# The end of a two-block transformer kernel: result tiles scaled and turned inside the last down projection, the root applied per token

## What was changed

Each result tile of the last down projection, once added to x, is multiplied by its channels' gain into one of two tiles `gained` (ScalarE for tiles 0 to 6, VectorE for tile 7). Behind the product of the next tile TensorE turns it with four transposes into one of two PSUM banks, and VectorE copies it into x_out. At the end the sum of squares is taken per token, by eight matmuls that have the square tile's 128 tokens as weights and one column of ones: four with the sum of the first seven squares, four with the eighth square itself. The root is then one value per token (128x4), and VectorE (token tiles 0 and 2) and ScalarE (1 and 3) multiply it into the rows of x_out; each token tile's store waits for its own scaling. The loop over the chunks of the last down projection is written out for TensorE.

```diff
-        with ExitStack() as scope:
-            x_out = sb("x_out", [P, TT, D], scope=scope)
+        x_out, gained = lay((72, "x_out", [TT, D], F32), (88, "gained", [2, S], F32))
...
-            sp.wait_ge(out_ready, KT)
             for t in range(TT):
+                if t % 2:
+                    sp.wait_ge(out_scaled, t // 2 + 1)
+                else:
+                    sp.wait_ge(out_ready, KT + t // 2 + 1)
                 sp.dma_start(out[0, t * P:(t + 1) * P, :], x_out[:, t, :]).then_inc(out_stored, 16)
...
+            def turn_result(k):
+
+                pe.wait_ge(normed_done, normed_tiles_before(LAST_NORM) + k + 1)
+                if k >= 2:
+                    pe.wait_ge(out_ready, k - 1)
+                for t in range(TT):
+                    last = pe.transpose(A[k % 2][:, t * P:(t + 1) * P], gained[:, k % 2, t * P:(t + 1) * P], ident)
+                last.then_inc(out_turned, 1)
...
+                    if half == 1 and l == 2 * DEPTH - 1:
+                        for j in range(KT):
+                            chunk_in(c0 + j)
+                            product(M[2 * (j % 2)][:, :], down_weight(j % 2), hidden if j else hidden_as_split, n).then_inc(w_used, 1)
+                            if j:
+                                turn_result(j - 1)
+                        break
...
-            norm(LAST_NORM)
-
-            for k in range(KT):
-                pe.wait_ge(normed_done, normed_tiles_before(LAST_NORM) + k + 1)
-                if k >= 4:
-                    pe.wait_ge(out_ready, k - 3)
-                for t in range(TT):
-                    last = pe.transpose(A[k % 4][:, t * P:(t + 1) * P], x[:, k, t * P:(t + 1) * P], ident)
-                last.then_inc(out_turned, 1)
+            pe.wait_ge(square_added, additions(LAST_NORM) + KT)
+            pe.wait_ge(square_done, norm_tiles(LAST_NORM) + KT)
+            for t in range(TT):
+                tokens = slice(t * P, (t + 1) * P)
+                pe.matmul(A[3][:, t:t + 1], square_sum[:, tokens], ones[:, 0:1], start=True, stop=False)
+                last = pe.matmul(A[3][:, t:t + 1], square[:, 1, tokens], ones[:, 0:1], start=False, stop=True)
+            last.then_inc(spread_done, 1)
+            turn_result(KT - 1)
...
                             squared(next_norm, k, k % 2)
+                            if k < KT - 1:
+                                if k >= 2:
+                                    act.wait_ge(out_turned, k - 1)
+                                act.activation(gained[:, k % 2, :], x[:, k, :], ACT.Copy, scale=col("final_norm_g_2", k))\
+                                   .then_inc(normed_done, 1)
...
-            norm_rows(LAST_NORM)
+            act.wait_ge(spread_done, LAST_NORM + 1)
+            act.activation(rstd_col[:, 0:TT], A[3][:, 0:TT], ACT.Ln, bias=eps[:, 0:1], scale=1.0 / D).then_inc(root_done, 1)
+            act.wait_ge(root_done, LAST_NORM + ROOT_0)
+            act.activation(rstd_col[:, 0:TT], rstd_col[:, 0:TT], ACT.Exp, scale=-0.5).then_inc(rstd_done, 1)
+            act.wait_ge(rstd_done, LAST_NORM + 1)
+            act.wait_ge(out_ready, KT)
+            for t in (1, 3):
+                act.activation(x_out[:, t, :], x_out[:, t, :], ACT.Copy, scale=rstd_col[:, t:t + 1]).then_inc(out_scaled, 1)
...
+            def result_out(k):
+
+                dve.wait_ge(out_turned, k + 1)
+                dve.tensor_copy(x_out[:, :, k * P:(k + 1) * P], A[k % 2][:, :].rearrange("p (t c) -> p t c", t=TT))\
+                   .then_inc(out_ready, 1)
...
                             down_chunk(c0 + j, j % 2, j, size[c0 + j + 2] if c0 + j + 2 < chunks else 0)
-                            add_square(next_norm, j, j % 2)
+                            if j < KT - 1:
+                                add_square(next_norm, j, j % 2)
+                            else:
+                                dve.wait_ge(normed_done, normed_tiles_before(LAST_NORM) + j)
+                                dve.wait_ge(out_turned, j - 1)
+                                dve.wait_ge(m_free, c0 + j + 3)
+                                dve.tensor_scalar(gained[:, j % 2, :], x[:, j, :], col("final_norm_g_2", j), None, ALU.mult)\
+                                   .then_inc(normed_done, 1)
+                            if j:
+                                result_out(j - 1)
...
+            result_out(KT - 1)
             dve.wait_ge(rstd_done, LAST_NORM + 1)
-            for k in range(KT):
-                dve.scalar_tensor_tensor(x[:, k, :], x[:, k, :], col("final_norm_g_2", k), rstd[:, :], ALU.mult, ALU.mult)\
-                   .then_inc(normed_done, 1)
-            for k in range(KT):
-                dve.wait_ge(out_turned, k + 1)
-                dve.tensor_copy(x_out[:, :, k * P:(k + 1) * P], A[k % 4][:, :].rearrange("p (t c) -> p t c", t=TT))\
-                   .then_inc(out_ready, 1)
+            dve.wait_ge(out_ready, KT)
+            for t in (0, 2):
+                dve.tensor_scalar(x_out[:, t, :], x_out[:, t, :], rstd_col[:, t:t + 1], None, ALU.mult).then_inc(out_ready, 1)
```

More of the change, by code:

```diff
@@ L338, in block_program @@
             sem("tap_done"), sem("conv_step"), sem("conv_done"), sem("acted_done"), sem("hid_hi_done"), sem("hid_lo_done"))
-        out_turned, out_ready, out_stored = sem("out_turned"), sem("out_ready"), sem("out_stored")
+        out_turned, out_ready, out_scaled, out_stored = (
+            sem("out_turned"), sem("out_ready"), sem("out_scaled"), sem("out_stored"))
         pool_landed, mem_landed, pos_landed = sem("pool_landed"), sem("mem_landed"), sem("pos_landed")
```

## The program it belongs to

```python
def rmsnorm_2(x, g):
    xf = x.astype(jnp.float32)
    y = xf * lax.rsqrt(jnp.mean(xf * xf, axis=-1, keepdims=True) + EPS)
    return (y * g.astype(jnp.float32)).astype(x.dtype)

def swiglu(h, w_gate_up, w_down):
    g, u = jnp.split(h @ w_gate_up, 2, axis=-1)
    return (jax.nn.silu(g) * u) @ w_down

# second_block, last lines
        x = x + swiglu(rmsnorm_2(x, norm_ffn_g[layer]), ffn_w_gate_up[layer], ffn_w_down[layer])
    return rmsnorm_2(x, final_norm_g)
```

## The kernel as it stood

| what | value |
|---|---|
| time before, median of 3 runs (lowest to highest) | 2900.18 us (2898.38 to 2900.63) |
| the profiled execution: own time, span | 2900.38 us, 2898.6 us |
| TensorE matmul busy in the span | 2819.1 us (97%) |
| VectorE busy | 1583.0 us (55%) |
| ScalarE busy | 1119.7 us (39%) |
| chain that ended last, by engine | PE 90%, DVE 6%, ACT 2%, issue 1%, DMA 1% |
| one ScalarE pass over a 128x512 tile (hid_hi, mean) | 632 ns |
| the four stores of the result, median from issue to landing | 3.9 us |

### One profiled run, no edit

The page is one execution under the profiler, slowest core; times in us unless marked ns, Lnnn a source line. Parts: engine busy times, 40 slices in busy tenths (PEclk is TensorE's granted clock), DMA queues, the critical chain, the costliest instruction groups (busy, mean ns, idle before and its releaser), DMA issues.

```text
span 2898.6 us, 34682 instructions
## 1 busy us (share of the span) xinstructions
PE 2819.1 (97%) x13227; PEld 2305.5 (80%) x13227; DVE 1583.0 (55%) x2156; ACT 1119.7 (39%) x1535; POOL 38.8 (1%) x36
## 2 busy tenths in 40 slices
PE   9999999999999998999999999999999899999998
PEld 7987778888889777888887878888878568788886
DVE  5377745446535765554567655434563445644344
ACT  3145434334313652542342444322443544533222
POOL 2000000000200000000000000000000000000000
PEclk9999999999999999999999999999999999999999
DMA  4211223332332113333233323333332113233322
GB/s 154 90 56 44 78 82 100 88 101 82 107 90 65 50 59 87 87 98 101 85 105 107 109 69 102 91 109 89 99 88 60 30 44 111 72 94 93 108 77 83
DMA packets 468130, 249.91 MB, mean 86 GB/s; under 512 B 21222, under 2 KB 463551, under 8 KB 467903
## 3 DMA queue, kind: packets, MB, share of 16 engines
q1 hardware_dynamic: 468031, 248.54, 29.4%
HBM read 246.41 MB, written 2.10 MB: 86 GB/s over the span
## 4 chain that ended last, share of the span: by engine, by line
PE 90%; DVE 6%; ACT 2%; issue 1%; DMA 1%; DVEq 0%; SPq 0%; ACTq 0%
PE M L681 25%; PE M L683 25%; PE M L682 25%; DVE w_lo L1960 1%; PE M L754 1%; PE M L755 1%; PE M L756 1%; PE A L874 1%; PE A L811 1%; PE A L842 1%; PE A L886 1%; PE A L855 0%; PE A L827 0%; PE A L681 0%; PE A L1154 0%
## 5 line engine op out<-in xcount | busy, mean ns | idle before, releaser
L681 PE MATMUL M<-h_hi,w_hi 128*128 128x512 f32 x2280 | 898.4, 394 | 2.7 <-DVE w_lo L1960 2.3
L682 PE MATMUL M<-h_lo,w_hi 128*128 128x512 f32 x2280 | 889.5, 390 | 0.0
L683 PE MATMUL M<-h_hi,w_lo 128*128 128x512 f32 x2280 | 889.1, 390 | 0.0
L1389 ACT ACTIVATE w_hi<-stage 128x1024 fp32r<-128x1024 f32 (+4 forms) x512 | 500.5, 1020 | 740.4 <-PE M L683 660.3
L1960 DVE TENSOR_TENSOR w_lo<-stage,w_hi 128x1024 fp32r<-128x1024 f32 (+4 forms) x512 | 594.3, 1199 | 112.7 <-ACT w_hi L1389 112.0
L681 PEld LDWEIGHTS M<-h_hi,w_hi 128*128 128x128 f32 x2280 | 428.9, 188 | 98.2 <-issue 5.6
L682 PEld LDWEIGHTS M<-h_lo,w_hi 128*128 128x128 f32 x2280 | 429.0, 188 | 90.4 <-issue 2.6
L683 PEld LDWEIGHTS M<-h_hi,w_lo 128*128 128x128 f32 x2280 | 428.9, 188 | 90.5
L681 PE MATMUL M<-hid_hi,w_hi 128*128 128x512 f32 x704 | 274.6, 390 | 6.9 <-DVE hid_lo L2094 6.9
L682 PE MATMUL M<-hid_lo,w_hi 128*128 128x512 f32 x704 | 273.9, 389 | 0.0
L683 PE MATMUL M<-hid_hi,w_lo 128*128 128x512 f32 x704 | 273.9, 389 | 0.0
(11 more groups left out here) (438 smaller groups left out, 3324.6 us busy)
## 6 DMA issues: line engine op xcount, KB each, us to landing
stage<-in_w_up SPq DMA_DIRECT2D x88, 512.0 KB, 4.3
stage<-in_ffn_w_gate_up SPq DMA_DIRECT2D x88, 512.0 KB, 4.0
stage<-in_w_in SPq DMA_DIRECT2D x80, 512.0 KB, 4.2
stage<-in_w_down SPq DMA_DIRECT2D x32, 384.0 KB, 3.6
stage<-in_ffn_w_down SPq DMA_DIRECT2D x32, 384.0 KB, 3.6
stage<-in_od_w_in SPq DMA_DIRECT2D x21, 512.0 KB, 3.9
stage<-in_w_down SPq DMA_DIRECT2D x32, 320.0 KB, 3.5
stage<-in_ffn_w_down SPq DMA_DIRECT2D x32, 320.0 KB, 3.3
```

The source lines that it names most:

```text
L681: pe.matmul(bank, a_hi, b_hi, start=(n == 0), stop=False)
L682: pe.matmul(bank, a_hi, b_lo, start=False, stop=False)
L683: last = pe.matmul(bank, a_lo, b_hi, start=False, stop=(n == k - 1))
L1389: act.activation(w_hi[:, s, part * HALF:part * HALF + n], stage[:, part, 0:n], ACT.Copy)\
```

## Expected

TensorE was taken to set the pace in the last down projection, followed by a tail that nothing overlaps. 9.5 us off the tail less 5.5 us in the stream saves about 4.0 of 2900.2: 2896.2 us, range 2893.7 to 2898.5.

## On the chip

Run time stayed within half a per cent, down by 0.27%.

| | before | changed |
|---|---|---|
| first set, median | 2900.63 us (7 runs) | 2891.06 us (7 runs) |
| second set, median | 2899.56 us (28 runs) | 2893.06 us (11 runs) |
| profiled execution: own time, span | 2900.38 us, 2898.6 us | 2890.97 us, 2889.2 us |

The ratio is 0.9973 with a 95% interval of 0.9962 to 0.9983 in the first set (9.6 us between the medians), and 0.9978 with 0.9969 to 0.9987 in the second (6.5 us). The change makes the kernel faster by 0.27% by the first set and 0.22% by the second.

The account below looks back on a forecast made before the run.

Parts of the forecast that it names:

- The tail behind the last residual add: Last down projection, add to first store: 15.2 us, forecast to shrink to about 5.7 us, 9.5 us earlier.
- eight column sums: Tail after the square: eight one-column matmuls at about 0.22 us each, an estimate, 1.8 us together.
- stores: End of the span: still issued one by one with the same bytes, so they keep their 6.8 us.
- the root ready as the last copy starts: Tail: the root per token was forecast to fit beside the other steps, adding no time of its own.
- the scaling: Tail before the first store: one scaling of 128x1024, about 0.75 us, against 0.48 for 512 columns.
- The last four transposes: Tail after the column sums: the last four transposes were forecast at 0.9 us.
- the price of the transposes in the stream of products: Tiles 0 to 5 turned between products push the end: 0.92 us a tile, 5.5 us for six.
- the prediction's sum: Whole kernel: 9.5 us off the tail less 5.5 us in the stream, about 4.0 us saved of 2900.2.
- The strongest way to the other side: Stream: switching costs as much as the transposes, 11 us together, time about 2901.7 us; no chance of its own given.

## Review

### Why the prediction had the right direction and too small a gain

**The main cause.** The tail behind the last residual add, which nothing overlaps, went from 15.22 us to 5.53 us. Before, VectorE bounded most of it: from the root to the first store it was busy 10.35 of 10.54 us with eight scalings (5.39 us) and eight copies out of PSUM. The change leaves one copy and one 0.75 us scaling ahead of the first store, because the gain is multiplied in as the tiles are made and the root is one value per token that can be applied after the turning. No run has one of these two without the other, so their shares are not split. The prediction said this tail would shrink by 9.5 us; it shrank by 9.69. Most of the terms it named were measured so: eight column sums in 1.78 us where it had 1.8, stores still 6.75 us, the root ready as the last copy starts. Two of them rested on bounds alone: 0.22 us a column sum, chosen between a weight load and a matmul's record, and 0.75 us for the scaling, chosen above the 0.48 us of half its width. That both came out to the digit is in part luck. The last four transposes took 0.63 us and not 0.9, by the same error as in the stream.

**The step that failed: the price of the transposes in the stream of products.** The prediction took 0.92 us a tile, 5.5 us for six, from sixteen transposes that took 3.67 us in the tail of the kernel before (from start to start four were 0.87 us even there). That they would push the end was right; their price was mis-sized. In that tail TensorE had been busy for 1.14 us of the 5.50 us ahead of them, and the granted clock was 0.50 (1.2 GHz). In the stream it is 1.00 (2.4 GHz): one transpose's record is 272 ns there against 421, a period with a turning is 7.29 us against 6.80 without, 0.49 us a tile, and the stretch grew by 2.98 us. With each turning in the stream done twice the period grew by another 0.40 us, so 0.1 us or less of the 0.49 is left for the switch between products and transposes. Two runs show that the clock makes the difference and not the place. With all tiles turned behind the last product, twelve transposes in a row at 1.00 started 0.11 us apart, against 0.22 us for the sixteen at 0.50. And with the old end kept and only its loop written out, one and the same line's transposes lasted 421 ns where the clock was 0.50 and 272 to 301 ns where it was 1.00. With 3.0 in place of 5.5 the prediction's sum gives 6.5 us saved; the stretch of the change measured 6.71, and the second set of timings has 6.5. The Trainium skill, "TensorE: Matmul & The Clock Gate", section "Part 1: The HAM clock gate", says that TensorE's clock is gated to half, 1.2 GHz, when it idles and runs at 2.4 GHz under load. By that rule, as an estimate from the page's two clocks, a pace read behind an idle stretch can be up to twice too slow for a busy one; this case's traces agree, with 0.22 us from one transpose to the next at 0.50 against 0.11 at 1.00.

**The clue was there.** The granted clock of the stretch with the transposes, 0.50 in the windows of the kernel before, was not read beside their duration; the clock of the stream, 1.00, was.

**The slow clock itself cost the old tail little.** It was VectorE's time that bounded it: VectorE was idle for only 0.19 us of the 10.54 from the root to the first store. In a run of the old end in which the half clock fell at another moment (0.69 over that stretch in place of 0.51), the first sixteen transposes took 3.47 us in place of 3.67, and the way from the eighth add to the first store was 14.88 us against 15.22.

**The strongest way to the other side did not come.** The fear was that switching between products and transposes would cost as much again as the transposes, 11 us in all, and make the kernel slower; the switch costs 0.1 us a tile or less.

**Moving the turning into the stream is not what saved the time.** With all eight tiles turned behind the last product, and the rest of the change kept, the way from the first add of the half to the end was 61.50 us against 62.87 in the changed kernel and 69.58 before. The copies then stay on the path (tail 7.13 us against 5.53), but the stream gets 2.98 us back. The two medians (2890.64 and 2893.06 us) agree in sign, with intervals that overlap.

**The first set's further 2.7 us are not shown to belong to the change.** Of the 5.1 us by which the first set lies under the forecast, 2.5 are the price of the transposes and 0.2 the tail; most of the rest lies ahead of anything that the change touches. The changed kernel's second trace starts the stretch 1.92 us later than its first, and the old kernel with only the loop written out and the buffer moved took 1.0002 times its time (0.9993 to 1.0011). Between 980 and 1140 us the changed kernel's first trace gains 3.2 us on that of before; the old end with its loop written out gains the same there and was no faster, so the new end is not what brings it. Half-clock stretches fall at other places from one execution to the next, and two of the three large shifts between the traces sit on one; the third, near 1000 us, was not traced to its cause. Nor do the times show a steady gain there: the difference of the medians less that of the traced stretch is 2.9 us for the changed kernel in the first set, about 0 in the second, 0.8 with all tiles turned at the end and -2.0 with seven tiles turned twice. Still, the two traces with the old end start the stretch latest (2828.99 and 2830.08 us, against 2823.95 to 2828.21 in four with the new one). A small effect on that earlier part, within the interval of the ratio, can't be excluded.

### What to carry to other kernels

Read the granted clock beside every TensorE duration that you mean to carry elsewhere: a time taken behind an idle stretch was here about twice what the same instruction cost inside a busy stream. When a normalisation closes a kernel, a factor per row that commutes with the rearrangement belongs at the very end, and a factor per channel at the place where the tiles are made; that takes the elementwise passes out of the tail whether or not the rearrangement overlaps anything. Once such passes are gone, work pushed into a stream without idle time lengthens it (here by 2.98 us for six tiles, to take another 1.6 us off the tail), so weigh the one against the other.

### What had not been expected of the hardware

Executions of one and the same kernel spread over 10 us (2894.75 to 2904.47 us for the kernel before, in 28), while the stretch of the change repeats within 0.2 us in two traces. In six traces (of five kernels, all with the same work up to there) the first add of the last half started anywhere from 2823.95 to 2830.08 us. A comparison of two single traces by their spans would have credited 2.7 us to the change; cut at common events, they don't.

In the old end with its loop written out, the granted clock rose from 0.50 to 1.00 at 2886.3 us, while TensorE had done nothing but transposes since 2883.17 us, and fell again at 2889.7 us, after TensorE had waited 1.86 us for copies and had turned two more tiles.
